# Gate projection on four column groups of TensorE, with a product that adds the partial sums

**Profile.** The page is one execution under the profiler, slowest core; times in us unless marked ns, Lnnn a source line. Parts: engine busy times, 40 slices in busy tenths (PEclk is TensorE's granted clock), DMA queues, the critical chain, the costliest instruction groups (busy, mean ns, idle before and its releaser), DMA issues.

```text
span 3149.4 us, 35006 instructions
## 1 busy us (share of the span) xinstructions
PE 3098.8 (98%) x13911; PEld 2492.0 (79%) x13916; DVE 1588.8 (50%) x2353; ACT 1117.7 (35%) x1730; POOL 13.8 (0%) x24
## 2 busy tenths in 40 slices
PE   8999999999999999999999999999999999999998
PEld 7748888886688888877888878887877888878887
DVE  6575765365567653554423463334554424453324
ACT  3354443223544432334423343222334323333222
POOL 0000000000000000000000000000000000000000
PEclk9999999999999999999999999999999999999999
DMA  6302232342032232412232323323412232323321
GB/s 197 113 8 89 101 98 94 100 135 92 8 100 95 94 101 94 140 48 81 71 96 94 94 87 94 100 94 101 127 54 68 81 99 89 94 88 100 94 94 67
DMA packets 86339, 289.30 MB, mean 92 GB/s; under 512 B 11305, under 2 KB 11321, under 8 KB 85921
## 3 DMA queue, kind: packets, MB, share of 16 engines
q1 hardware_dynamic: 84016, 279.75, 27.9%
q0 software_dynamic: 1440, 6.00, 0.5%
q10 hardware_dynamic: 720, 1.31, 0.1%
HBM read 272.33 MB, written 2.10 MB: 87 GB/s over the span
## 4 chain that ended last, share of the span: by engine, by line
PE 94%; DVE 3%; ACT 2%; issue 1%; DMA 0%; ACTq 0%; DVEq 0%; POOLq 0%
PE banks L396 75%; PE banks L458 8%; PE banks L425 3%; PE banks L724 2%; PE banks L365 1%; PE banks L703 1%; PE banks L528 1%; PE banks L497 1%; PE banks L552 1%; PE banks L540 1%; PE banks L751 0%; PE banks L777 0%; ACT prob_e L870 0%; DVE prob_e L1393 0%; PE banks L688 0%
## 5 line engine op out<-in xcount | busy, mean ns | idle before, releaser
L1249 DVE TENSOR_TENSOR w_lo<-w_raw,w_hi 128x1024 fp32r<-128x1024 f32 (+1 forms) x512 | 612.3, 1207 | 895.6 <-ACT w_hi L817 894.4
L817 ACT ACTIVATE w_hi<-w_raw 128x1024 fp32r<-128x1024 f32 (+1 forms) x512 | 526.8, 1041 | 834.6 <-PE banks L396 754.1
L396 PE MATMUL banks<-h_hi,w_hi 128*128 128x512 f32 x2304 | 713.1, 391 | 10.5 <-DVE w_lo L1249 10.5
L396 PE MATMUL banks<-h_lo,w_hi 128*128 128x512 f32 x2304 | 710.6, 390 | 0.0
L396 PE MATMUL banks<-h_hi,w_lo 128*128 128x512 f32 x2304 | 710.4, 390 | 0.0
L396 PEld LDWEIGHTS banks<-h_hi,w_hi 128*128 128x128 f32 x2304 | 431.5, 188 | 100.1 <-issue 12.1
L396 PEld LDWEIGHTS banks<-h_lo,w_hi 128*128 128x128 f32 x2304 | 433.2, 188 | 89.9
L396 PEld LDWEIGHTS banks<-h_hi,w_lo 128*128 128x128 f32 x2304 | 432.9, 188 | 90.2
L396 PE MATMUL banks<-hid_hi,w_hi 128*128 128x512 f32 x668 | 206.6, 391 | 0.0
L396 PE MATMUL banks<-hid_hi,w_lo 128*128 128x512 f32 x668 | 205.8, 389 | 0.0
L396 PE MATMUL banks<-hid_lo,w_hi 128*128 128x512 f32 x668 | 205.7, 389 | 0.0
(11 more groups left out here) (277 smaller groups left out, 3164.3 us busy)
## 6 DMA issues: line engine op xcount, KB each, us to landing
w_raw<-weights SPq DMA_DIRECT2D x496, 512.0 KB, 3.6
scratch<-scratch SPq DMA_DIRECT2D x128, 64.0 KB, 2.0
w_raw<-weights SPq DMA_DIRECT2D x16, 256.0 KB, 2.6
scratch<-scratch SPq DMA_DIRECT2D x32, 128.0 KB, 2.6
decay<-tables POOLq DMA_DIRECT2D x2, 1024.0 KB, 5.8
y_fm<-x_resid SPq DMA_DIRECT2D x8, 256.0 KB, 2.3
x_resid<-x_fm ACTq DMA_DIRECT2D x5, 256.0 KB, 8.2
rope<-tables POOLq DMA_DIRECT2D x2, 512.0 KB, 3.8
```

What stands on the lines that cost most here:

```text
L396: mm = e.matmul(bank[b][:, :], wt[:, k, j * P:(j + 1) * P], a[:, kt, :], start=kt == 0 and step == 0, stop=kt == k_tiles - 1 and step == 2)
L817: e.activation(m.w_hi[u % HL][:, 0:n], m.raw[u % RAW][:, 0:n], ACT.Copy).then_inc(*mark("w_hi", u))
L1249: e.tensor_tensor(m.w_lo[u % HL][:, 0:n], m.raw[u % RAW][:, 0:n], f32(m.w_hi[u % HL][:, 0:n]), ALU.subtract).then_inc(*mark("w_lo", u))
```

**Starting point.**

- median of 3 runs: 3151.28 us (3148.63 to 3153.77)
- the profiled execution: 3151.21 us, span 3149.4 us
- granted TensorE clock: 0.995
- busy, share of the span: TensorE products: 3098.8 us, 98%
- VectorE: 1588.8 us, 50%
- ScalarE: 1117.7 us, 35%
- gate products L751, both layers: 14.1 us, 32 passes
- chain that ended last: TensorE 94%, VectorE 3%, ScalarE 2%, issue 1%

**Task.**

```python
proj = x @ w_in[l]
(r_q, r_k, r_v, r_g, m_qk, m_v, m_o, m_i, m_f, g_a, g_b) = jnp.split(proj, IN_OFFSETS, axis=-1)
...
i_pre = m_i.astype(f32) + b_if[l, :MLSTM_HEADS].astype(f32)     # 4 columns
f_pre = m_f.astype(f32) + b_if[l, MLSTM_HEADS:].astype(f32)     # 4 columns
o_ml = _head_norm(_mlstm(mq, mk, mv, i_pre, f_pre), ...) * jax.nn.sigmoid(m_o)
```

**Change tried.** The weights of the gates are packed into 32 columns (the first eight used). Feature tile kt goes to column group kt % 4 of the array, which is output partitions 32 (kt % 4) and following, of bank 4; each group accumulates two feature tiles. ScalarE copies the whole bank to SBUF, and one more fp32 product with a 128x36 matrix of zeros and ones adds the four parts into bank 5, rows 0 to 3 and 32 to 35. That product is issued after the first weight unit of the q/k products.

```diff
-        GB = 7
-        bank_is_free(GB)
+        bank_is_free(4)
         for kt in range(DT):
+            rows = slice(kt % 4 * 32, kt % 4 * 32 + 32)
             w.wait_ge(*after("x_shifted" if layer else "x_normed", (st, kt)))
-            g = e.matmul(bank[GB][0:36, :], m.p("w_if" + L, kt * 36, 36), m.x[:, kt, :], start=kt == 0, stop=kt == DT - 1)
-        g.then_inc(*mark("gate_rows", L))
-        freed[GB] = ("row_z", L)
-        gemm_fm("mqk" + L, DT, DT, m.h_hi, m.h_lo, ready, lambda f: ("mqk_copy", (L, f)))
+            g = e.matmul(bank[4][rows, :], m.p("w_if" + L, kt * 32, 32), m.x[:, kt, :], start=kt < 4, stop=kt >= 4,
+                         skip_group_check=True)
+            if kt >= 4:
+                g.then_inc(*mark("gate_parts", (L, kt)))
+        freed[4] = ("gate_copy", L)
+
+        def fold_gate_parts():
+            w.wait_ge(*after("gate_copy", L))
+            bank_is_free(5)
+            e.matmul(bank[5][0:36, :], m.p("fold", 0, 36), m.scr[4][:, :], start=True, stop=True).then_inc(*mark("gate_rows", L))
+            freed[5] = ("row_z", L)
+
+        gemm_fm("mqk" + L, DT, DT, m.h_hi, m.h_lo, ready, lambda f: ("mqk_copy", (L, f)), beside=fold_gate_parts)
...
         tmp = scr[4][R, :]
+        w.wait_ge(*after("gate_parts", (L, DT - 1)))
+        e.activation(scr[4][:, :], bank[4][:, :], ACT.Copy).then_inc(*mark("gate_copy", L))
         w.wait_ge(*after("gate_rows", L))
-        e.activation(a_row[R, :], bank[7][R, :], ACT.Identity, bias=bi).then_inc(*mark("row_i", L))
-        e.activation(z[R, :], bank[7][32:36, :], ACT.Identity, bias=bf).then_inc(*mark("row_z", L))
+        e.activation(a_row[R, :], bank[5][R, :], ACT.Identity, bias=bi).then_inc(*mark("row_i", L))
+        e.activation(z[R, :], bank[5][32:36, :], ACT.Identity, bias=bf).then_inc(*mark("row_z", L))
...
+    fold = np.zeros((P, 36))
+    for group in range(4):
+        fold[group * 32 + np.arange(8), [0, 1, 2, 3, 32, 33, 34, 35]] = 1
+    put("fold", fold)
```

More of the change, by code:

```diff
@@ L47 @@
         ("fconv_w", 3 * 2 * FT), ("fconv_b", 2 * FT))]
-    + [("lambdas", 4 * HD)]
+    + [("lambdas", 4 * HD), ("fold", 36)]
     + [(f"{n}{l}", c) for l in range(2) for n, c in (
-        ("w_if", DT * 36), ("b_i", 1), ("b_f", 1), ("b_merge", 2 * DT), ("mconv_w", 4 * DT), ("mconv_b", DT),
+        ("w_if", DT * 32), ("b_i", 1), ("b_f", 1), ("b_merge", 2 * DT), ("mconv_w", 4 * DT), ("mconv_b", DT),
         ("ret_g", DT), ("ml_g", DT), ("ln1_g", DT), ("ln1_b", DT), ("ln2_g", DT), ("ln2_b", DT))]
@@ L2065 @@
         put("fconv_b" + L, tiles(a["ffn_conv_b"][l]))
-        w_if = np.zeros((D, 36), np.float32)
-        w_if[:, 0:4] = a["w_in_2"][l][:, 6144:6148]
-        w_if[:, 32:36] = a["w_in_2"][l][:, 6148:6152]
-        put("w_if" + L, w_if.reshape(DT, P, 36).transpose(1, 0, 2).reshape(P, -1))
+        w_if = np.zeros((D, 32), np.float32)
+        w_if[:, 0:8] = a["w_in_2"][l][:, 6144:6152]
+        put("w_if" + L, w_if.reshape(DT, P, 32).transpose(1, 0, 2).reshape(P, -1))
         params[0:4, PARAMS["b_i" + L][0]] = a["b_if_2"][l][0:4]
```

**Outcome.** The edit hardly moved the run time (-0.16%).

The changed kernel took 3145.45 us (median of 20 runs), the kernel before 3151.03 us (20 runs): 5.6 us less, a ratio of 0.9984 (0.9978 to 0.9990). The span of the profiled execution fell from 3149.4 to 3143.8 us; its granted clock is 0.996.

A forecast was written before the change was run, and what follows sets the result against it. TensorE, busy for 98% of the span, was taken to bound the kernel; per layer 7.46 - 1.75 - 0.87 - 0.25 - 1.3 = 3.3 us saved, two layers 6.6, less a little for imperfect overlap: 3145.2 us, range 3142.0 to 3149.5.

The forecast's parts named there:

- TensorE sets the end: Whole kernel: TensorE is busy for 98% of the span, so what it saves or loses at the gates moves the end.
- The wait of 0.47 us for the last copy goes: Start of the gates: the 0.47 us wait for a copy of bank 7 goes, as bank 4 was copied earlier.
- Four groups overlap as two did in the attention: Gate products: sixteen passes on four column groups take 16 x 0.437 / 4 = 1.75 us; twofold overlap only, 3.5.
- The fold costs 0.87 us and the changes between product shapes on TensorE 0.25: After the first q/k weight unit: the fold adds two passes, 0.87 us, and 0.25 is allowed for changes of form.
- TensorE arrives 1.3 us too early at the fourth unit: Fourth q/k unit: VectorE finishes its needed weight remainder about 1400.8, TensorE is there at 1399.51 and waits 1.3 us.
- The sum of 3.3 us per layer, less a little: Per layer: 7.46 - 1.75 - 0.87 - 0.25 - 1.3 = 3.3 us saved; two layers 6.6, less a little.
- imperfect overlap: Whole time: a little taken off the 6.6 us saving of two layers, giving 3145.2 us.
- The chances: Whole kernel time against the kernel before: faster 0.40, same 0.53, slower 0.07.

**Why the prediction was right.**

The main cause: four column groups work at the same time. The sixteen passes of the gate products took 1.93 us instead of 7.06 in each layer; with the same kernel on one column group they took 7.05 us again and the kernel took 3154.96 us, slower than the 3150.69 us of the kernel before beside it. With four groups it took 3145.45 us against 3151.03, a ratio of 0.9984 (0.9978 to 0.9990). The forecast was 3145.2 us. In the lines below, a unit is a weight unit of the next stage's q/k products, 24 products each; the fold is the product that adds the four parts; durations inside a layer are those of the first layer unless it says otherwise.

- *TensorE sets the end, so what is saved on it moves the end.* Right. From the last product ahead of the gates to the fourth unit of the next stage, a layer took 23.93 us before and 20.92 after. Twice that difference is 6.0 us; the medians differ by 5.6.

- *The wait of 0.47 us for the last copy goes, since the gates move to a bank that was copied earlier.* Right: the gate products follow the last output product at once. Together with the other bank and the narrower weights this was worth 0.55 us per layer, as the kernel on one column group shows (6.91 us where 7.46 were before).

- *Four groups overlap as two did in the attention; the parts take 1.75 us.* Right in kind, short by a little: 1.79 us from the last product ahead to the first behind (1383.43 - 1381.64). The forecast drew this from two groups and had no row with four; with two groups the same passes took 3.63 us, so that it scales from one to two to four. By the rows four groups are 7.05 / 1.93 = 3.7 times as fast as one. The Trainium skill, TensorEngine Tiling, section Theoretical Speedup, gives up to 4 times where the small dimension is at most 32; with the 32 weight columns used here the trace stays a little below that (3.7). For three column tiles the Trainium skill, TensorE: Matmul & The Clock Gate, section Measured speedup vs the span model, states 2.38 times; no run here used three.

- *The fold costs 0.87 us and the changes between product shapes on TensorE 0.25.* Right: from the first unit's start to the second's 6.64 us (1390.07 - 1383.43), where it was 5.59 before (1394.07 - 1388.48), so 1.05 for the fold with its changes of shape, against 1.12 forecast for all of them. With the 0.15 by which the unit behind the fold is slower (see the sum) it is 1.20. No run parts the two terms.

- *TensorE arrives 1.3 us too early at the fourth unit.* Right: 1.29 us in both layers. The reading behind it was that ScalarE starts the gate rows only behind the fold, and that each engine runs in order, so that the split of the fourth unit comes last. With that split put ahead of the gate rows on both engines the wait was gone, the layer took 19.45 us in place of 20.92, and the kernel took 3142.61 us. With the fold issued ahead of the first unit the wait was gone too, at the price of 0.80 us for the copy.

- *The sum of 3.3 us per layer, less a little.* Too high by 0.3: it came to 7.46 - 1.79 - 1.05 - 1.29 - 0.32 = 3.01 us. The term not forecast is the last: between the second and the fourth unit 12.49 us passed (1402.56 - 1390.07) where 10.88 did before, so 0.32 more than the idle time. Of it 0.15 is a slower start behind the fold: that unit took 5.59 us (1395.66 - 1390.07), where the unit in its place took 5.44 before. The other 0.17 stands at the end of the third unit: its products follow each other 0.45 us apart with records of 0.61, and the idle time of 1.29 counts only from the end of the last record. The time met the forecast closely in part by luck: two layers at 3.3 make 6.6, half a microsecond was taken off for imperfect overlap, which cost only 0.04 per layer, and that allowance covered the term that was left out. The saving forecast was 6.1 us (from 3151.28, the median of the three runs that it started from, to 3145.2), the one measured 5.6.

- *The chances.* The forecast gave 0.53 to a time within 0.2% of the one before and 0.40 to a faster one, and itself lay 0.19% below. The ratio measured is 0.16% below 1 (0.10 to 0.22%): the likelier case came, but forecast and measurement both lie so near 0.2% that this says little. That the change was so small for a stage made almost four times as fast is shown by the sum: of the 5.67 us that the products and their wait gave, 2.66 went to the fold, the new wait and the 0.32 us around them.

**What to carry to other kernels.**

Products with few output columns can share TensorE's columns, and here the gain followed the number of groups (7.05, 3.63 and 1.93 us with one, two and four); what has to be counted against it is the extra product that adds the parts, and the copy in front of it. When an engine in front gets faster, look at what it now reaches early: here a third of what the fold left of the saving (1.47 of 4.48 us per layer) was lost to a weight split that stood in program order behind a serial chain of about 11 us (1390.18 to 1401.20), and moving that split ahead of the chain, into time in which both engines idled, gave half as much again in this stage. On small changes, measure the stage between two marks in the traces; at 3 us out of 3,150 it repeated within 0.05 us from layer to layer, while whole runs spread over 8 us.

**What the runs showed of the hardware beyond what was expected.**

The two passes of a product did not hold up the product that follows on another group. The kernel issues one feature tile's product after another, each of two passes; had the second pass of one tile held up the first pass of the next, four groups would have gained about twofold (an estimate from the 0.43 us between passes on one group: the four products of a round would then start that far apart). The table of windows of the changed kernel, for the gate products alone (stretch, length, then busy time and number of records that touch it, for products and weight loads), shows four at work from the first slices on, and up to eight where one round ends in the records and the next begins:

```profile
1381.50:1381.70 0.20, 0.13 (x4) 0.13 (x8) 1.00 0.00 0
1381.70:1381.90 0.20, 0.20 (x4) 0.03 (x4) 1.00 0.00 0
1381.90:1382.10 0.20, 0.20 (x8) 0.07 (x4) 1.00 0.00 0
```

The weight loads overlap too: the first eight, 0.11 us each, lie within 0.16 us.

```profile
1381.57 0.16 PEld L751 LDWEIGHTS banks<-x_resid,params_sb 128*32 128x32 f32 x8 [0.33 <-issue]
```
